# Triangular inverse in a DeltaNet kernel: products on 32- and 64-wide squares, the transposed update as a product of its own

**Profiler page.** One profiled execution on the slowest core, in us unless ns is written; L12 is line 12 of the kernel. 1 busy time (PEld: TensorE's weight loads), 2 busy tenths in 40 slices (PEclk: granted clock), 3 DMA queues, 4 the chain that ended last, 5 costly groups with the idle time before them and its releaser, 6 DMA issues. The chain is left out here.

```text
span 3839.1 us, 51015 instructions
## 1 busy us (share of the span) xinstructions
PE 3659.8 (95%) x21015; PEld 2645.5 (69%) x21015; DVE 1101.5 (29%) x2516; ACT 858.0 (22%) x1947; POOL 575.6 (15%) x444
## 2 busy tenths in 40 slices
PE   7999999999699999999979999999996999999996
PEld 3667667554388778877847677675545778887784
DVE  3546445212511111111135445451124111111112
ACT  3434433103310000000043334330132000000001
POOL 0210210001122222222220111100011100111000
PEclk8999999999799999999989999999997999999998
DMA  6210210123368777777540211201424777777775
GB/s 237 76 66 23 75 66 23 33 101 135 133 213 279 264 253 279 266 264 264 179 144 24 75 44 45 75 7 33 170 99 144 248 251 270 255 271 256 246 275 179
DMA packets 337508, 608.77 MB, mean 159 GB/s; under 512 B 14248, under 2 KB 89390, under 8 KB 336272
## 3 DMA queue, kind: packets, MB, share of 16 engines
q1 hardware_dynamic: 321696, 564.58, 41.7%
q0 software_dynamic: 15744, 43.26, 5.1%
HBM read 555.30 MB, written 53.56 MB: 159 GB/s over the span
## 5 line engine op out<-in xcount | busy, mean ns | idle before, releaser
L1091 PE MATMUL ps<-area,ring 128*128 128x160 f32 x8192 | 1125.4, 300 | 5.2 <-DMA ring<-in_w_up_dram 5.2
L1091 PEld LDWEIGHTS ps<-area,ring 128*128 128x128 f32 x8192 | 1118.1, 191 | 12.2 <-issue 12.2
L645 PE MATMUL ps<-ring 128*128 128x512 f32 (+1 forms) x1440 | 528.4, 525 | 2.0 <-POOLq L359 2.0
L645 PEld LDWEIGHTS ps<-ring 128*128 128x128 f32 x1440 | 272.2, 191 | 256.3 <-issue 245.5
L1109 PE MATMUL ps<-ring,area 128*128 128x512 f32 x1024 | 447.9, 595 | 0.0
L1381 ACT ACTIVATE area<-ps 128x160 f32<-128x160 f32 x256 | 77.9, 304 | 1523.7 <-PE ps L1091 1523.7
L1809 DVE TENSOR_TENSOR area<-ps,area 128x160 f32<-128x160 f32 x256 | 83.0, 324 | 1049.5 <-ACT area L1381 1049.5
L1109 PEld LDWEIGHTS ps<-ring,area 128*128 128x128 f32 x1024 | 191.9, 190 | 234.5 <-issue 232.8
L984 PE MATMUL ps<-area,ring 128*128 128x512 f32 x600 | 272.8, 603 | 2.7 <-POOLq L359 2.7
L608 PE MATMUL ps<-cst,area 128*128 128x128 f32 x1420 | 193.5, 284 | 84.7 <-DMA area<-xnorm,curi 18.9
L1936 POOL DMA_INDIRECT xres<-area,curi x64 | 102.4, 1600 | 1132.0 <-DVE area L1815 1086.4
(11 more groups left out here) (299 smaller groups left out, 3670.4 us busy)
## 6 DMA issues: line engine op xcount, KB each, us to landing
ring<-in_w_gate_dram SPq DMA_DIRECT2D x64, 2048.0 KB, 8.0
ring<-in_w_up_dram SPq DMA_DIRECT2D x64, 2048.0 KB, 12.9
ring<-in_w_down_dram SPq DMA_DIRECT2D x64, 2048.0 KB, 15.2
ring<-in_w_ada_dram SPq DMA_DIRECT2D x20, 2048.0 KB, 8.1
ring<-in_w_in_dram SPq DMA_DIRECT2D x48, 512.0 KB, 5.2
area<-xres SPq DMA_DIRECT2D x40, 512.0 KB, 5.0
xres<-area SPq DMA_DIRECT2D x23, 512.0 KB, 2.6
area<-cumulated SPq DMA_DIRECT2D x8, 1280.0 KB, 5.9
```

The lines of the kernel that those rows point to most:

```text
L645: last = mm(dst[:, a:b], hw[:, j, k, :], hT[:, k, a:b], start=(k == 0), stop=(k == KT - 1))
L1091: last = mm(ps[:, at:at + CAP], slot(2 * half + i)[:, k, P * (m % 4):P * (m % 4) + P], xeT[b][:, k, :], start=(k == 0), stop=(k == KT - 1))
```

**Starting point.**

- time, median of 3 runs: 3831.93 us (3829.03 to 3836.64)
- the profiled execution: its own time: 3840.88 us
- its span: 3839.1 us
- TensorE (PE) busy: 3659.8 us, 95% of the span
- weight loads (PEld) busy: 2645.5 us, 69%
- VectorE (DVE) busy: 1101.5 us, 29%
- ScalarE (ACT) busy: 858.0 us, 22%
- mean granted TensorE clock: 0.973 of full speed

**Reference program.**

```
lmat = jnp.where(strict, jnp.einsum('bhcik,bhcjk->bhcij', kb, k) * decay, 0.0)
amat = lmat + jnp.eye(DN_CHUNK, dtype=lmat.dtype)
rhs = jnp.concatenate([v * beta[..., None], kb * jnp.exp(gc)[..., None]], axis=-1)
sol = lax.linalg.triangular_solve(amat, rhs, left_side=True, lower=True, unit_diagonal=True)
```

**Modification.** Each product of the inverse is done on diagonal squares of the tile (32 wide for s up to 16, 64 wide for s = 32, and the two off-diagonal 64x64 halves for s = 64) in place of the whole 128x128 tile. The update for `U` is a product with the operands exchanged (`DD` as the weights, `PP` as the moving operand), in two sides per square, into the PSUM tile `PROD`; the copy to `RS`, its semaphore and the transposes are gone. The second product, for `DD`, now follows the one for `U`, and VectorE merges both straight from PSUM, `U` first.

```diff
--- before.py
+++ after.py
@@ -86,15 +86,31 @@
 
         U = area[:, 6400:8960].rearrange("p (d c n) -> p d c n", d=2, n=P)
         DD = area[:, 8960:11520].rearrange("p (d c n) -> p d c n", d=2, n=P)
-        DM, MT, RS, PP = (area[:, at:at + N].rearrange("p (c n) -> p c n", n=P) for at in (11520, 12800, 14080, 15360))
+        DM, MT, D2, PP = (area[:, at:at + N].rearrange("p (c n) -> p c n", n=P) for at in (11520, 12800, 14080, 15360))
         GB, QK = pair(16640), pair(16640)
-        D2, U2 = RS, PP
+        U2 = PP
         v_silu = area[:, 2560:3840]
 
         def both_ways(pair_of, a, b, s):
 
             view = pair_of[:, 0, a:b, :]
             return bass.AP(view.tensor, view.offset, [view.ap[0], (2 * s, (b - a) * P // (2 * s)), (N + s, 2), (1, s)])
+
+        HALVES = [slice(0, 64), slice(64, P)]
+
+        def squares_of(s):
+
+            n = max(32, 2 * s)
+            return [slice(at, at + n) for at in range(0, P, n)]
+
+        def square_both_ways(pair_of, cc, s, part):
+
+            view = pair_of[part, 0, cc, part]
+            return bass.AP(view.tensor, view.offset, [view.ap[0], (2 * s, (part.stop - part.start) // (2 * s)), (N + s, 2), (1, s)])
+
+        def one_side(square, s, side):
+
+            return square.rearrange("p (a h n) -> p a h n", h=2, n=s)[:, :, side]
 
         def blocks(ap, s):
             return ap.rearrange("p c n -> p (c n)").rearrange("p (a h n) -> p a h n", h=2, n=s)
@@ -263,8 +279,8 @@
         cum_rows_out, cum_rows_sb, cum_kept, cum_in = (lsem(x) for x in (
             "cum_rows_out", "cum_rows_sb", "cum_kept", "cum_in"))
         square_rows_ps, square_rows_sb = lsem("square_rows_ps"), lsem("square_rows_sb")
-        mt_ps, lm_ready, u_ps, u_merged, d_merged, back_ps, back_sb, prod_ps, prod_sb = (lsem(x) for x in (
-            "mt_ps", "lm_ready", "u_ps", "u_merged", "d_merged", "back_ps", "back_sb", "prod_ps", "prod_sb"))
+        mt_ps, lm_ready, u_ps, u_merged, d_merged, back_ps, prod_ps, prod_sb = (lsem(x) for x in (
+            "mt_ps", "lm_ready", "u_ps", "u_merged", "d_merged", "back_ps", "prod_ps", "prod_sb"))
         pairs_set, u2_ready, d2_ready = lsem("pairs_set"), lsem("u2_ready"), lsem("d2_ready")
         tile_in = [lsem(f"tile_in{t}") for t in range(T)]
         tile_out = [lsem(f"tile_out{i}") for i in range(4)]
@@ -781,24 +797,13 @@
                             else:
                                 pe.wait_ge(u_merged, 3 * i + g + 1)
                             for cc in range(a, b):
-                                last = mm(chunks(PROD[g])[:, cc - a], LM[:, cc],
-                                          both_ways(U, cc, cc + 1, s) if i else U2[:, cc], start=True, stop=True)
+                                for part in squares_of(s):
+                                    last = mm(chunks(PROD[g])[part, cc - a, part], LM[part, cc, part],
+                                              square_both_ways(U, cc, s, part) if i else U2[part, cc, part],
+                                              start=True, stop=True)
                             last.then_inc(prod_ps, 1)
                         if i == 0:
                             z_fill(3)
-                        for g, (a, b) in enumerate(SETS):
-                            pe.wait_ge(prod_sb, 3 * i + g + 1)
-                            if i == 0:
-                                pe.wait_ge(d2_ready, g + 1)
-                                pe.wait_ge(vtok_ready, g + 1)
-                            else:
-                                pe.wait_ge(d_merged, 3 * i + g + 1)
-                            for cc in range(a, b):
-                                last = mm(chunks(BACK[g])[:, cc - a], PP[:, cc],
-                                          both_ways(DD, cc, cc + 1, s) if i else D2[:, cc], start=True, stop=True)
-                            last.then_inc(back_ps, 1)
-                        if i == 0:
-                            z_fill(len(z_steps))
                         elif i < 4:
                             if i == 1:
                                 pe.wait_ge(z_out, 2)
@@ -815,15 +820,41 @@
                             if i == 4:
                                 last.then_inc(fill_ps, 1)
                         for g, (a, b) in enumerate(SETS):
-                            pe.wait_ge(back_sb, 3 * i + g + 1)
+                            pe.wait_ge(prod_sb, 3 * i + g + 1)
+                            if i == 0:
+                                pe.wait_ge(d2_ready, g + 1)
+                            else:
+                                pe.wait_ge(d_merged, 3 * i + g + 1)
                             for cc in range(a, b):
-                                last = transposes(chunks(PROD[g])[:, cc - a], RS[:, cc])
+                                if i == 0:
+                                    for part in squares_of(s):
+                                        last = mm(chunks(PROD[g])[part, cc - a, part], D2[part, cc, part], PP[part, cc, part],
+                                                  start=True, stop=True)
+                                    continue
+                                for side in range(2):
+                                    for part in squares_of(s):
+                                        last = mm(one_side(chunks(PROD[g])[part, cc - a, part], s, side),
+                                                  DD[part, 1 - side, cc, part], one_side(PP[part, cc, part], s, side),
+                                                  start=True, stop=True)
                             last.then_inc(u_ps, 1)
+                        for g, (a, b) in enumerate(SETS):
+                            if i == 0:
+                                pe.wait_ge(vtok_ready, g + 1)
+                            for cc in range(a, b):
+                                for part in squares_of(s):
+                                    last = mm(chunks(BACK[g])[part, cc - a, part], PP[part, cc, part],
+                                              square_both_ways(DD, cc, s, part) if i else D2[part, cc, part],
+                                              start=True, stop=True)
+                            last.then_inc(back_ps, 1)
+                        if i == 0:
+                            z_fill(len(z_steps))
 
                     for g, (a, b) in enumerate(SETS):
                         pe.wait_ge(u_merged, 15 + g + 1)
                         for cc in range(a, b):
-                            last = mm(chunks(PROD[g])[:, cc - a], LM[:, cc], both_ways(U, cc, cc + 1, 64), start=True, stop=True)
+                            for half, other, d in ((*HALVES, 0), (*HALVES[::-1], 1)):
+                                last = mm(chunks(PROD[g])[other, cc - a, half], LM[half, cc, other], U[half, d, cc, half],
+                                          start=True, stop=True)
                         last.then_inc(prod_ps, 1)
                     pe.wait_ge(fill_out, 3)
                     ada_products(1)
@@ -831,9 +862,9 @@
                         pe.wait_ge(prod_sb, 15 + g + 1)
                         pe.wait_ge(d_merged, 15 + g + 1)
                         for cc in range(a, b):
-                            for d in range(2):
-                                half = slice(64 * d, 64 * d + 64)
-                                last = mm(chunks(PROD[g])[half, cc - a], DD[:, d, cc, half], PP[:, cc], start=True, stop=True)
+                            for half, other, d in ((*HALVES, 0), (*HALVES[::-1], 1)):
+                                last = mm(chunks(PROD[g])[half, cc - a, other], DD[half, d, cc, half], PP[half, cc, other],
+                                          start=True, stop=True)
                         last.then_inc(u_ps, 1)
 
 
@@ -1254,9 +1285,6 @@
                         for g, (a, b) in enumerate(SETS):
                             act.wait_ge(prod_ps, 3 * i + g + 1)
                             f(PP[:, a:b], chunks(PROD[g])[:, 0:b - a], ACT.Copy).then_inc(prod_sb, 1)
-                        for g, (a, b) in enumerate(SETS[0:3 if i < 5 else 0]):
-                            act.wait_ge(back_ps, 3 * i + g + 1)
-                            f(RS[:, a:b], chunks(BACK[g])[:, 0:b - a], ACT.Copy).then_inc(back_sb, 1)
                         if i == 0:
                             act.wait_ge(fill_ps, 1)
                             for half in range(2):
@@ -1555,7 +1583,7 @@
                                           blocks(chunks(PROD[g])[:, 0:b - a], s)).then_inc(u_merged, 1)
 
                     def merge_d(i, s, g, a, b):
-                        dve.wait_ge(back_sb, 3 * (i - 1) + g + 1)
+                        dve.wait_ge(back_ps, 3 * (i - 1) + g + 1)
                         if i == 1:
                             dve.wait_ge(d_merged, g + 1)
                         v.copy_predicated(both_ways(DD, a, b, s), over(partner[i], b - a),
@@ -1582,13 +1610,10 @@
                     for i, s in enumerate(LEVELS):
                         if i < 1:
```

(7 more changed lines are left out.)

**Outcome.** Run time stayed within half a per cent, up by 0.38%.

The changed kernel takes 3847.27 us (median of 7 runs, 3844.89 to 3856.68) and the kernel before 3832.66 us (7 runs, 3829.03 to 3840.73): a ratio of 1.0038, 95% interval 1.0024 to 1.0052. It is slower by 14.6 us.

What follows compares the result with a forecast made beforehand. The prediction took TensorE to bound the kernel in the inverse; four levels save 6 us, the first 2.6 and the last 2.6, 11 us a head, 88 in all, giving 3744 us, range 3700 to 3835.

Steps and rivals of the forecast that it cites:

- TensorE bounds the kernel where the change acts: In the inverse of ten tiles, TensorE sets the 6.4 us level; ScalarE and VectorE keep pace, two merge rounds taking 3.4.
- the change shortens a level: In the inverse, dropping one ScalarE copy and the transposes saves two hand-overs; a level takes 4.9 us instead of 6.4.
- The price of a small pair: In a small level of 320 load-and-multiply pairs, a 32-wide diagonal pair costs 14 ns: 1.1 + 2.2 + 1.1 us.
- the forecast's sum: Inverse per head: four levels save 6 us, the first 2.6, the last 2.6: 11 us, 88 in all.
- The strongest way to a slower kernel: Squares in different row strips don't overlap in one PSUM bank: 27 ns a pair, small level 9 us, kernel near 3890.
- The size of the range: Whole kernel: 3700 to 3835 us; faster 0.75, within 0.2% 0.06, slower 0.19.

**Why the prediction was wrong.**

**That TensorE bounds the kernel where the change acts: right.** It was busy 46.5 of the 48.0 us of an inverse. With squares of 64 in place of 32 it is busy for all of 38.9 us, and the kernel takes 3763.85 us.

**That the change shortens a level, and that merges can follow straight from PSUM: right, but not by the lost transposes.** With squares of 64 in place of 32 a level with four filling transposes takes 5.4 us where it took 6.4, without the wait of 0.17 us for VectorE. The last two levels changed alone took 11.3 us in place of 14.4, and the kernel 3812.69 us, 20 us less than before. The gain lies in the two products, 2.50 and 2.40 us on the whole tile and about 1.3 us each on squares of 64. The update for `U` as a product takes 2.5 us, more than the transposes that it replaces (fourteen took 1.69 us, the four that are left take 0.66).

**The price of a small pair (14 ns estimated): a little too high for the array, and the wrong resource.** The forecast was a kernel 88 us faster, 3744 us; it came out 14.6 us slower. The array took 80 pairs of 32 in 0.81 to 0.93 us, 11 ns each. What failed is the step from pairs to time: it priced the 320 load-and-multiply pairs of a small level (s = 4 to 16) by the array alone (4.9 us with the filling) and put the delivery of their instructions at nothing. This is the main cause of the result: in one head the three levels of 320 pairs took 5.6, 11.4 and 12.1 us, the last with more filling. The loop over heads grew from about 1,670 loads and multiplies to about 3,930 and was loaded anew for each head: the instruction queue moved 166 packets of 16 KB in place of 45. A block of 256 instructions, 128 pairs, came each 3.85 us, which is 30 ns a pair, three times the array's price. Where the array used blocks up sooner than that, the small levels ran in steps of one block with pauses of 0.8 to 2.3 us in one head, about 10 us of idle time in each inverse, and the inverse took 48.5 to 52.0 us where it took 48.0 before and the forecast's sum made it 37. Issuing the second product of three levels twice, 15 blocks in all, cost 58.2 us, 3.9 us a block; squares of 64, which halve the pairs of the small levels, took all the pauses away and gave 83 us back.

The sum also counted s = 32 among the levels of 32-wide squares. Its squares are 64 wide: 160 pairs at some 31 ns, 5.0 us, where the sum had 4.5 for 320 pairs at 14 ns. That the two come so near is luck.

The Trainium skill, "Advanced Engine Details and Errata", section "ISA Cache", gives TensorE 128 KB of instructions in lines of 16 KB, 256 instructions. The runs agree with the line, one packet for each 256, and bear on the size: a loop with 1,667 loads and multiplies stayed, one with 1,925 was loaded anew (control instructions not counted). "Runtime: NRT & Kernel Launch", section "Instruction fetch mechanics", has the cost of crossing a block "mostly hidden"; that holds here for the products on 64-wide squares, which show no pause, and not for these, where a crossing left up to 2.3 us open in one head.

**The strongest way to a slower kernel, as named (squares in different row strips don't overlap in one PSUM bank, 27 ns a pair): wrong mechanism.** The four squares of a tile lie in one bank, and their pairs took 11 ns. The supply happened to set nearly that price, 30 ns, by another route and only where the array ran ahead of it.

**The clock.** The forecast said nothing of it. Its fall from 1.00 to about 0.54 for 20 us of an inverse comes behind the first pause, which lies at the full clock, and doubles the time of TensorE's work there (3.62 us in place of 1.9 for the same eight products). It is part of the loss and not the origin of the pauses; with squares of 64, without pauses, it stays at 1.00. How much it costs by itself isn't settled. Inverses at a mean of 0.73 to 0.80 took 50.7 to 52.0 us and those at 0.82 to 0.83 took 48.5 to 49.2, some 2 us less, but all eight have pauses of about 10 us. Up to the first pause, for 12 us, the 32-wide products and the filling between them ran at 1.00; whether they'd keep the clock up through a whole inverse, if their instructions came in time, wasn't tried.

**The size of the range.** It ended at 3835 us, about the time before, although "slower" had a chance of 0.19 and the one slower kernel that was priced stood near 3890 us. The measured 3847 us lies between the two.

**What to carry to other kernels.**

Splitting a product into n small ones multiplies the instructions, and a float32 product is four of them; count the instructions of the loop body and of its densest stretch beside the array's time. Here supply was one 256-instruction block per 3.85 us (15 ns an instruction), free for any stretch that uses its instructions more slowly, and a loop with 1,925 loads and multiplies was loaded anew where one with 1,667 was not. The better split was the wider one: squares of 64 cost three times a 32-wide pair on the array and made the kernel 1.9% faster than before, because they stayed below that rate.

**What was not expected of the hardware.**

- Loads and multiplies of 32x32 squares on the diagonal, all writing one PSUM bank, go at 11 ns a pair (80 in 0.81 to 0.93 us), although one multiply is shown as some 200 ns long.
- An engine's pause for its own program has no releaser in the trace: it reads as "issue" in the middle of a line, at equal distances. The other sign is in the instruction queue's packets: 0 in a head before and about 15 after, one of them 2 to 3 us ahead of each new start.
- Loading 7 to 10 blocks a head anew cost no measurable time where no stretch used them up faster than they came: a head without its inverse takes 100.3 us before, 100.3 with the last two levels changed alone and 100.5 with squares of 64, and neither inverse has a pause.
